# A modulated RMS norm ahead of a projection: factor and shift applied to the projection's output instead of its input

## The edit

The projection to the latents no longer reads h. ScalarE makes x3T, which is x times the column scale (1 + scale) * norm1_g, with the shift as a 257th column of each block. Each of the five chunks multiplies its weights with these 257 columns. ScalarE copies the 256 columns and the 257th one out of PSUM, VectorE multiplies the 256 by the rms factor, and ScalarE adds the shift's product as a bias, once squared for the latents' norm and once plain. The squares of x are added up in pairs on VectorE ahead of four matmuls with ones, and these matmuls and the spreading of the factor stand after the second and third chunk. The full h is still made, for the other projections; the 40-column projection waits for it now. One of the two calls of the norm's `spread(True)` with its 6.0 us of the pace's clock and its `fill()` of expert work goes away. The scaling of mod_cols is moved ahead of the residual.

```diff
--- before.py
+++ after.py
@@ -162,7 +162,7 @@
             continue
         SQUARES[_h][_name] = _at
         _at += _n
-ADDED = {(h, name): 5 * h + n + 3 for h in range(HALVES) for n, name in enumerate(("z1", "x1", "z2", "x2", "z3"))}
+ADDED = {(h, name): 6 * h + n + 3 for h in range(HALVES) for n, name in enumerate(("z1", "x1", "z2", "x2", "z3", "x3"))}
 ADDED[0, "x0"], ADDED[0, "mem"] = 1, 2
 
 
@@ -308,7 +308,8 @@
             return v
         xT = region(X0, KB, W)
         hT = region(H0, KB, W)
-        zT = region(Z0, KB, W)
+        zT = region(Z0 + 64, KB, W)
+        x3T = region(Z0, KB, W + 1)
         sqT = region(S0, KB, W)
         sq_next = region(F0 + 2048, KB, W)
 
@@ -345,6 +346,7 @@
         k_tok = region(F0, TH, HEADS, QK)
         kT = region(F0 + 2048, HEADS, SEQ)
         cqT = kT[:, 0:5, W:SEQ]
+        shift_cq = sb("shift_cq", [P, 5])
         v_mla = region(F0 + 6144, NT, 512)
         v_fox = region(F0 + 8192, TH, 512)
         q_tok = region(S0, TH, HEADS, QK)
@@ -455,7 +457,7 @@
                  "vfox_back x2_back mem_saved kv_saved mla_saved rows_saved x2_saved "
                  "w_used x0_ready lin_ready lin_evacuated sq_ready sq_added rstd_ready rbc_ready h_ready mem_ready "
                  "ones_ready acc_zero sig_c x_ready silu_ready v_sq_ready vstd_ready vs_ready wsp_ready yb_ready pooled_ready "
-                 "early_ready early_evacuated gates_ready q_zero prev_ready merged_ready rq_ready r4_ready hid_ready hid_squared mod_ready ada_used cqn_ready "
+                 "cq_scaled cq_shifted early_ready early_evacuated gates_ready q_zero prev_ready merged_ready rq_ready r4_ready hid_ready hid_squared mod_ready ada_used cqn_ready "
                  "s_ready neg_ready p_ready pt_ready pt_copied av_done o_normed sink_arg sink_exp "
                  "gain_ready fl_arg fl_exp fl_ready ext_ready trig_arg trig_ready gain2_ready tok_sq tok_ss tok_std tok_ready "
                  "h2_sq h2_std h2_ready h2_copied x2_ready routed e_ready gate_arg gate_exp wide_zero "
@@ -695,7 +697,7 @@
             norms = [0]
             sq_seen = [0]
 
-            def sums_of_added(hf, name, b=None):
+            def sums_of_added(hf, name, b=None, outs=1):
 
                 b = bank() if b is None else b
                 n, other = (KB, KB - 1) if name[0] == "z" else (KB // 2, 1)
@@ -706,7 +708,7 @@
                         last = mm(b[:, t:t + 1], sqT[:, k, t * P:(t + 1) * P], ones[:, 0:1],
                                   start=k == 0 and t == 0, stop=k == other, skip_group_check=True)
                 sq_seen[0] += n
-                results(last)
+                results(last, outs)
 
             def sums(nb, first=0, sq=sqT, b=None, each=1):
 
@@ -1048,13 +1050,28 @@
                     results(last)
                 mark("norm3")
                 norm(hf, "z3")
-                sums(KB, each=2)
-                spread(True)
-                clock[0] += 6.0
-                fill()
                 mark("cq")
-                linear_fm(hT, 5, first_wait=h_block)
-                linear_tok(hT, 1, 40)
+                b_sums = bank()
+
+                def cq_chunk(c):
+
+                    w, b = take(), bank()
+                    for k in range(KB):
+                        if c == 0:
+                            h_block(k)
+                        last = mmw(b[:, 0:W + 1], w[:, k * P:(k + 1) * P], x3T[:, k, :], start=k == 0, stop=k == KB - 1)
+                    release[0] += 1
+                    tick(3.55)
+                    return last
+                for c in range(FIRST_OUTS):
+                    cq_chunk(c)
+                sums_of_added(hf, "x3", b_sums, 1 + FIRST_OUTS)
+                results(cq_chunk(2))
+                spread()
+                for c in (3, 4):
+                    results(cq_chunk(c))
+                h_seen[0] += KB
+                linear_tok(hT, 1, 40, first_wait=h_block)
                 sums(3)
                 sums(2, first=3)
                 banks = [bank() for _ in range(TH)]
@@ -1395,6 +1412,18 @@
                 if hf:
                     experts_now.until(pace.at(hf, stage, part))
 
+            def raw_cq(k):
+
+                b = ready()
+                ac.activation(shift_cq[:, k:k + 1], b[:, W:W + 1], ACT.Copy)
+                ac.activation(cqT[:, k, :], b[:, 0:W], ACT.Copy).then_inc(S["lin_evacuated"], 1)
+
+            def shifted_cq(hf, k):
+
+                ac.wait_ge(S["cq_scaled"], 5 * hf + k + 1)
+                ac.activation(sqT[:, k, :], cqT[:, k, :], ACT.Square, bias=shift_cq[:, k:k + 1]).then_inc(S["sq_ready"], 1)
+                ac.activation(cqT[:, k, :], cqT[:, k, :], ACT.Identity, bias=shift_cq[:, k:k + 1]).then_inc(S["cq_shifted"], 1)
+
             def dense(hf):
                 if hf == 0:
                     ac.dma_start(xT, T["xT"][0]).then_inc(S["x_in"], 16)
@@ -1527,17 +1556,26 @@
                 ac.wait_ge(S["r4_ready"], hf + 1)
                 norm_std(D, times=r_4)
                 for j in range(KB // 2):
-                    residual_pair(2, j)
+                    ac.wait_ge(S["x_ready"], KB // 2 * (3 * hf + 2) + j + 1)
+                    ac.activation(x3T[:, 2 * j:2 * j + 2, W:W + 1], mod_cols[:, 2 * j:2 * j + 2].unsqueeze(2), ACT.Copy)
+                    for k in (2 * j, 2 * j + 1):
+                        ac.activation(x3T[:, k, 0:W], xT[:, k, :], ACT.Copy, scale=mod_cols[:, KB + k:KB + k + 1]).then_inc(S["h_ready"], 1)
+                    ac.activation(sqT[:, 2 * j:2 * j + 2, :], xT[:, 2 * j:2 * j + 2, :], ACT.Square).then_inc(S["sq_ready"], 1)
                 norm_std(D)
+                for k in range(FIRST_OUTS):
+                    raw_cq(k)
+                for k in range(FIRST_OUTS):
+                    shifted_cq(hf, k)
+                until(hf, "cq", 0.2)
+                raw_cq(2)
                 for k in range(KB):
                     ac.wait_ge(S["mod_ready"], KB * hf + k + 1)
                     ac.activation(hT[:, k, :], hT[:, k, :], ACT.Identity, bias=mod_cols[:, k:k + 1]).then_inc(S["h_ready"], 1)
-                until(hf, "cq")
-                for k in range(5):
+                shifted_cq(hf, 2)
+                for k in (3, 4):
                     until(hf, "cq", k / 10)
-                    b = ready()
-                    ac.activation(sqT[:, k, :], b[:, 0:W], ACT.Square).then_inc(S["sq_ready"], 1)
-                    ac.activation(cqT[:, k, :], b[:, 0:W], ACT.Copy).then_inc(S["lin_evacuated"], 1)
+                    raw_cq(k)
+                    shifted_cq(hf, k)
                 for t in range(TH):
                     evac(misc_tok[:, t, :], width=40)
                 norm_std(384)
@@ -2075,12 +2113,22 @@
                     st(ve.tensor_tensor(hid[:, k, :], hid[:, k, :], hid[:, k, :], ALU.mult), S["hid_squared"])
                 add_squares(hf, "z3", "down")
                 until(hf, "norm3")
-                residual(lin["ss5"], times=r_sq)
                 if hf == 0:
                     ve.wait_ge(S["early_evacuated"], FOX_K_EARLY)
                     st(ve.scalar_tensor_tensor(mod_cols[:, KB:], mod_cols[:, KB:], 1.0, cols[:, COLS["norm1_g"]], ALU.add, ALU.mult))
+                residual(lin["ss5"], times=r_sq)
+                add_pairs(hf, "x3")
                 spread(lin["ss6"])
+
+                def scale_cq(k):
+
+                    ve.wait_ge(S["lin_evacuated"], lin["cq"] + k + 1)
+                    st(ve.tensor_tensor(cqT[:, k, :], cqT[:, k, :], rbc, ALU.mult), S["cq_scaled"])
+                for k in range(FIRST_OUTS):
+                    scale_cq(k)
                 scale_blocks(hT, xT, mod_cols[:, KB:], KB, S["mod_ready"])
+                for k in range(FIRST_OUTS, 5):
+                    scale_cq(k)
                 if hf == 0:
                     ve.wait_ge(S["pos_in"], 16)
                     st(ve.tensor_copy(pos_f, pos_i[:, :]))
```

## The computation

```python
def _rms_norm(x, g):
    xf = x.astype(jnp.float32)
    y = xf * lax.rsqrt(jnp.mean(xf * xf, axis=-1, keepdims=True) + EPS)
    return (y * g.astype(jnp.float32)).astype(x.dtype)

def _modulate(x, g, shift, scale):
    return _rms_norm(x, g) * (1.0 + scale) + shift

def second_block(x, c, ...):
    ...
    h = _modulate(x, norm1_g, shift1, scale1)
    proj = h @ w_in
    cq, ckv, kpe, fq, fk, fv, fl = jnp.split(proj, list(np.cumsum(IN_SPLITS)[:-1]), axis=-1)
    q_a = (_rms_norm(cq, mla_qa_g) @ w_uq)...
    kv_a = (_rms_norm(ckv, mla_kva_g) @ w_ukv)...
    ...
```

## Where the time went without the edit

| | |
|---|---|
| time, median of 3 runs | 2501.72 us (2499.76 to 2513.85) |
| span of the profiled execution | 2607.5 us |
| TensorE matmul busy | 2023.8 us (78%) |
| VectorE busy | 1327.2 us (51%) |
| ScalarE busy | 503.5 us (19%) |
| GpSimd busy | 1076.8 us (41%) |
| chain that ended last | TensorE 62%, issue 13%, VectorE 12%, GpSimd 4%, DMA 3%, ScalarE 2% |

### One profiled run, no edit

The page is one execution under the profiler, slowest core; times in us unless marked ns, Lnnn a source line. Parts: engine busy times, 40 slices in busy tenths (PEclk is TensorE's granted clock), DMA queues, the critical chain, the costliest instruction groups (busy, mean ns, idle before and its releaser), DMA issues.

```text
span 2607.5 us, 26629 instructions
## 1 busy us (share of the span) xinstructions
PE 2023.8 (78%) x9392; PEld 1389.1 (53%) x9392; DVE 1327.2 (51%) x2969; ACT 503.5 (19%) x1204; POOL 1076.8 (41%) x1090
## 2 busy tenths in 40 slices
PE   8999999999889879998999999798723344423435
PEld 6888788886568757775777764455500000000001
DVE  5554110013238965557645359553776566575660
ACT  3312232012532221133110123322200000000000
POOL 2110000000004545545555445554576666667665
PEclk9999999989889979999999889789856556556667
DMA  7586334434239969998999989878999999999998
GB/s 281 180 325 210 106 129 153 154 121 139 83 140 347 391 228 380 387 393 313 392 386 405 374 299 345 310 283 337 351 359 388 381 372 357 381 355 387 350 377 320
DMA packets 214998, 780.08 MB, mean 299 GB/s; under 512 B 23923, under 2 KB 26547, under 8 KB 213843
## 3 DMA queue, kind: packets, MB, share of 16 engines
q0 software_dynamic: 155120, 564.84, 56.8%
q1 hardware_dynamic: 57560, 208.49, 22.2%
q10 hardware_dynamic: 2187, 5.05, 0.6%
HBM read 771.70 MB, written 6.58 MB: 298 GB/s over the span
## 4 chain that ended last, share of the span: by engine, by line
PE 62%; issue 13%; DVE 12%; another core or an unknown queue 4%; POOL 4%; DMA 3%; ACT 2%; ACTq 0%; SPq 0%; POOLq 0%; DVEq 0%
PE bank L637 47%; PE bank L901 5%; POOL main L570 3%; PE bank L835 2%; PE bank L853 2%; DVE main L1871 2%; DMA main<-in_peer_v,idx_v 1%; DVE dots L1871 1%; PE bank L844 1%; DVE ring L1871 1%; ACT main L1248 1%; PE bank L719 1%; DMA ring<-in_w_stream 1%; DVE best_v L1817 1%
## 5 line engine op out<-in xcount | busy, mean ns | idle before, releaser
L637 PE MATMUL bank<-main,ring 128*128 128x256 f32 x4864 | 1083.7, 383 | 16.8 <-ACT main L1248 4.3
L637 PEld LDWEIGHTS bank<-main,ring 128*128 128x128 f32 x4864 | 924.8, 192 | 176.9 <-issue 44.4
L570 POOL DMA_INDIRECT main<-in_peer_v,idx_v x512 | 518.6, 1013 | 438.0 <-PE bank L901 244.5
L901 PE MATMUL bank<-main,w_wide 128*32 128x512 f32 x2048 | 397.0, 797 | 308.0 <-issue 152.3
L570 POOL DMA_INDIRECT main<-in_peer_u,idx x427 | 440.4, 1031 | 343.1 <-DVE dots L1871 169.0
L901 PEld LDWEIGHTS bank<-main,w_wide 128*32 128x32 f32 x2048 | 81.3, 133 | 565.7 <-issue 564.3
L1871 DVE CUSTOM_DVE_ANT_0 main<-h_a,main 128x1024 f32<-128x1024 f32 x256 | 313.7, 1225 | 101.2 <-DMA main<-in_peer_u,idx 87.6
L1248 ACT ACTIVATE main<-bank 128x256 f32<-128x256 f32 (+3 forms) x304 | 124.3, 421 | 716.4 <-PE bank L637 582.1
L637 PE MATMUL bank<-ring,main 128*128 128x512 f32 (+3 forms) x624 | 239.6, 537 | 9.7 <-DMA ring<-in_w_stream 7.4
L1871 DVE CUSTOM_DVE_ANT_0 main<-bank,main 128x1024 f32<-128x1024 f32 x144 | 176.3, 1224 | 59.2 <-remote 26.4
L637 PEld LDWEIGHTS bank<-ring,main 128*128 128x128 f32 x624 | 109.5, 196 | 112.9 <-issue 96.1
(11 more groups left out here) (253 smaller groups left out, 1534.1 us busy)
## 6 DMA issues: line engine op xcount, KB each, us to landing
ring<-in_w_stream SPq DMA_DIRECT2D x372, 512.0 KB
main<-in_w_ada POOLq DMA_DIRECT2D x48, 512.0 KB, 9.1
main<-in_peer_v,idx_v POOLq DMA_INDIRECT x512
main<-in_peer_u,idx POOLq DMA_INDIRECT x427
main<-in_sub_keys SPq DMA_DIRECT2D x2, 1024.0 KB
main<-rows_d SPq DMA_DIRECT2D x1, 1536.0 KB
ring<-in_peer_u,idx POOLq DMA_INDIRECT x85
main<-in_xT ACTq DMA_DIRECT2D x1, 1024.0 KB, 5.4
```

Of the source, the lines that this page charges most:

```text
L570: gp.indirect_dma_start(rows_buf[slot], None, table, bass.IndirectOffsetOnAxis(ap=where, axis=0)).then_inc(landed[slot], 16)
L637: ins = pe.matmul(o, lhsT, rhs, **kw)
L901: last = mm(y_bank[half][s * CG:(s + 1) * CG, :], w_wide[:, lo:lo + CG], v_buf[slot][:, half * 512:(half + 1) * 512], start=q == 0, stop=q ...
```

## Forecast, written ahead of the run

It took a serial norm to hold up TensorE once in each half, with ScalarE bounding the projection after the change. Savings of 6.4 us (half 0) and 5 us (half 1) sum to 11.4 us, so 2490 us, range 2482 to 2502.

## Timing with the edit

Change in run time: -0.52%.

The changed kernel takes 0.9948 of the time before, with a 95% interval of 0.9929 to 0.9967: about 13 us less on 2501.72. The median of its 13 runs is 2497.28 us, beside 2506.95 for the kernel before in the same comparison; two of the 13 runs, of 4190 and 5878 us, were disturbed and are left out of the ratio. The same kernel timed again, in a second comparison, gave 0.9961 (0.9939 to 0.9983).

What follows compares the result with a forecast made beforehand.

Steps and rivals of the forecast that it cites:

- Half 0, predicted 6.4 us: Projection to the latents in half 0: no longer waiting for the norm, its end moves from 600.7 to 594.3, 6.4 us saved.
- 1.85 us a pair: Scaled blocks in half 0: ScalarE bounds the projection at 1.85 us per pair of blocks, the last there at about 577.7.
- the first two chunks: Start of half 0's projection: the first chunk ends near 578.2, and the four after it take 3.5 us each.
- the spreading: Spreading of the norm's factor, inside half 0's projection: counted as 1.2 us of the time to its end at 594.3.
- That all of it arrives at the end: Tail behind half 1 (741 us, DMA at 0.95): it starts earlier but doesn't shrink.
- Half 1, predicted 8 us up to the end of the chunks and 3 of them given back: Half 1's projection: five chunks end near 1510 instead of 1518, 8 us earlier; some given back by VectorE's undone dots, 5 counted.
- The term of 5 us for half 1: Half 1's share of the forecast: 5 us counted, out of 8 us earlier, as expert dots left undone come back later.
- the sum of 11.4: Whole kernel: 6.4 us from half 0 plus 5 from half 1, 11.4 us saved, so 2490 us.
- The sum matmuls: Sums of the squares of x in half 0: four matmuls instead of 32, taking 0.9 us.
- The rival, 2506 us: Half 1's VectorE waits delay dots and gathers; serial scale-and-shift makes latents late in both halves: 2506 us; chance of slower 0.10.

## Looking back

### Why the prediction was right

It said 2490 us, 11.4 less; 0.9948 of 2501.72 is 2488.7, 13 less (the interval is 8 to 18 us), and a second timing of the changed kernel gave 0.9961 (0.9939 to 0.9983), 10 less. The main cause of the gain is that the projection to the latents no longer stands behind the rms norm, together with the cut of the sum matmuls from 16 to 4, without which the move gains nothing that can be measured. In half 0 TensorE starts the projection at 571.4 us instead of 581.8, never waits for the full h that the 40-column projection reads, and reaches the value projection, the one of 512 columns behind it, 7.3 us sooner. With the change in half 0 alone the kernel took 0.9969 of the time (0.9943 to 0.9996), that is 7.8 us less, by these ratios the larger part of the whole.

In what follows, the last feed-forward output is where the stretch of the change begins, the value projection and the 384-column projection come behind it in this order, the matmuls of the routing's key scores close the dense work of each half, and the tail is what comes after the last of them. The kernel before and the changed one were each profiled twice.

- **Half 0, predicted 6.4 us.** Measured 7.3 in the trace up to the value projection, and 7.8 up to the end of the chunks, which is what was predicted. ScalarE was predicted to bound the scaled blocks at 1.85 us a pair, which put the last of them at 577.7. It was no limit. The copies run into one another (two of them in 0.89 us), and ScalarE just keeps up with the 1.44 us in which VectorE makes a pair of the residual: it starts each pair 0.04 us after VectorE has it done, and the last block was there at 576.0. TensorE was busy in 4.56 of the 5 us from 571 to 576, at a granted clock of 0.50; VectorE's pace and that clock are what its first chunk went by. So two terms were too large: the first two chunks end 0.7 us earlier than predicted, the 0.3 us of earlier start left out, and the spreading, counted with the 1.2 us that it took in the kernel before at a clock of 0.50, delays the next chunk by 0.44. The serial scaling, shifting and squaring of the last chunks cost TensorE nothing in half 0: the last square was done at 595.4 us and the latents' sums started at 595.96. They took 0.6 us more than before, at a granted clock of 0.57. In the second trace of the changed kernel, and in that of the kernel which puts the latent factor ahead of the dots in half 1, half 0 took 31.9 us from the last feed-forward output to the value projection, against 34.1 here and 41.3 before, so 7.3 is not its most; what differs is the clock, as the same instructions take less there (the latents' sums 2.37 us instead of 3.98, at a granted clock of 1.00).
- **That all of it arrives at the end.** Held for the tail. From the last key score of half 1 to the end the traces have 681 to 683 us, whatever was saved ahead of it; the kernel before has 681.8 in its second trace and the changed one 681.7. The first trace of the kernel before, with 739, is the exception, and it has no edit that could explain it.
- **Half 1, predicted 8 us up to the end of the chunks and 3 of them given back.** The mechanism was right. The end of the five chunks in the old order was read too early, as 1518: in that trace 1.9 us of expert work stand in front of the fifth chunk, and it ends at 1520.2. Up to the value projection the new order saves 8 us against the fastest trace of the old one (43.9 to 35.8) and 12 against the others (47.9 to 48.3). Then 4 to 7 are given back, more than the 3 predicted: from the value projection to the 384-column one the changed kernel takes 25.2 us and the one with the change in half 1 alone 23.8, the old order 18.5 to 19.8. In the changed kernel 3.4 us of it are a wait for VectorE (5.1 with the change in half 1 alone), and 2.6 are the 16 instructions behind it, 9.6 us instead of 7.0. VectorE, held by the scaling of the outputs, starts its routing and dots 30.5 us after the last feed-forward output instead of 19.9, and they stand in front of the latents' factor. With the factor put ahead of them the wait went, but a like one of 4.05 us came before the second factor and the kernel took 0.9966 (0.9946 to 0.9986), no less than the changed one.
- **The term of 5 us for half 1** can't be confirmed by the time. With the change in half 1 alone the kernel took 0.9989 (0.9967 to 1.0011), which is 2.8 us less with 5.5 either way. In the traces the stretch to the 384-column projection takes 59.5 to 61.0 us with the change and 62.4 to 68.1 without, a saving of 1.4 to 8.6. Further on the old order's traces differ by 27 us between the last feed-forward output of half 1 and its last key score (362 to 389), those with the change in half 1 by 2 (366.3 to 368.5), so single traces can't tell what is left of it there. That the sum of 11.4 came so near is in part luck: a half 0 that was 1 us too small, and a half 1 whose 5 us the runs neither show nor exclude.
- **The sum matmuls.** The prediction spoke of 32 matmuls against four. They are 16, as a float32 matmul stands in the trace as two instructions; the time of the four (0.9 us) was right. What it didn't say is that the move and this part only pay together. With the squares added up and the old order kept, the kernel took 1.0023 (0.9992 to 1.0053), and the sums in half 0 ended 1 us later. With the order moved and all 16 sum matmuls kept, half 0 still reached the value projection 4.7 us sooner, but the kernel took 1.0004 (0.9987 to 1.0021), about 10 us more than the changed kernel (2507.46 and 2497.37 us). As long as TensorE idles during the norm, sum matmuls cost little; once it works through it, all 16 cost 2.7 us more than the four, and the chunk after them 1.7 more at a lower clock, in each half.
- **The rival, 2506 us**, by late latents and put-off gathers. The put-off dots and the late factor of half 1 are real, but they only eat into its saving; in half 0 the latents weren't late, and the tail with its gathers didn't grow.

What stays open: how much half 1 gives; and where the moved order with 16 sum matmuls, 4.7 us sooner in half 0 in its trace and 3.8 sooner at the first key score, loses the rest, as its interval allows 3.3 us of gain at the end. The parts by halves were timed as 0.9969 and 0.9989, together 0.9958, which agrees with 0.9948 and 0.9961 for the whole. The change also takes 6.0 us out of the pace's clock and one call that fills in expert work. These went away with the moved order in every kernel that had it, so their own effect on half 1 isn't shown; in half 0 there is no expert work to pace.

### What to carry to other kernels

A norm's factor is a scalar per token, so a projection can run on the unnormed input and be scaled at its output, with the shift as one more column. The gain is TensorE's wait for the norm (10.4 us at the start here) less what TensorE now does in the middle of the projection (1.2 us for the sums and the spreading) and what its chunks lose, the first of them at a granted clock of 0.50 (1.0 us). Cut the sums with such a move: they cost little while TensorE waits for them anyway, and full price once it doesn't; here the move gained nothing measurable without that. Look at what the engine that does the scaling did in that time before: where it had other work to interleave, part of the saving comes back as a wait behind it.

### What the runs showed of the hardware

The 257th column cost nothing that can be seen: 16 instructions with 257 columns took 3.73 us, as 16 with 256 took 3.72.

The granted clock in half 0, in the kernel before (second trace) while it waited and summed, and in the changed one during its first chunk and behind it (us, PE, PEld, DVE, ACT, POOL, PEclk, DMA share, GB/s):

```profile
571.00:580.00 9.00, 6.96 (x32) 6.90 (x32) 5.46 (x9) 2.53 (x5) 0.00 (x0) 0.59 0.01 2
```

```profile
571.00:576.00 5.00, 4.56 (x11) 3.68 (x12) 4.76 (x8) 5.00 (x15) 0.00 (x0) 0.50 0.32 105
576.00:592.00 16.00, 16.00 (x81) 14.12 (x80) 6.42 (x14) 7.27 (x23) 0.53 (x1) 1.00 0.47 157
```

The granted clock fell behind one-column matmuls while TensorE was shown busy, in some traces and not in others. In the kernel with the order moved and 16 sum matmuls, these ran for 3.63 us without a gap, at a granted clock of 1.00; the next 3 us were granted 0.67 on average, between 2.4 and 1.2 GHz, and the chunk there took 5.41 us instead of 3.73, in half 1 as in half 0. After the 0.95 us of the four it stayed at 1.00. Behind the latents' sums of half 1 (2.39 us) the next 16 instructions took 8.81 us in both traces of the changed kernel, and 7.11 with the latent factor put ahead of the dots. The Trainium skill, TensorE: Matmul & The Clock Gate, section What's actually happening, says that "the default state is throttled, and activity releases the throttle". The trace agrees for the first chunk of half 0, granted 0.50 up to 576 us and 1.00 behind it.

The first trace of the kernel before was 93 us longer than the second with the same work. Half 0 took 41.34 and 41.35 us from the last feed-forward output to the value projection; most of the difference was in the tail, 739 us instead of 682, where the DMA engines moved 365 GB/s instead of 397. Why isn't shown. Spans of single profiles are a poor measure of a change of half a per cent.
